# A two-layer mixer block: more half pieces between the first steps of a recurrent chain, a merge moved behind two projections with its own buffer, and filler matmuls taken out

**Trace summary.** One profiled execution on the slowest core, in us unless ns is written; L12 is line 12 of the kernel. 1 busy time (PEld: TensorE's weight loads), 2 busy tenths in 40 slices (PEclk: granted clock), 3 DMA queues, 4 the chain that ended last, 5 costly groups with the idle time before them and its releaser, 6 DMA issues.

```text
span 1942.9 us, 34150 instructions
## 1 busy us (share of the span) xinstructions
PE 1882.1 (97%) x14477; PEld 1737.7 (89%) x14477; DVE 1310.0 (67%) x1864; ACT 943.8 (49%) x1150; POOL 124.2 (6%) x82
## 2 busy tenths in 40 slices
PE   9999999999999999999999999999999999889998
PEld 9889999999988999998888888888899989789978
DVE  7975566654599647665556668989888456856563
ACT  5353345434444423444435457767756453445453
POOL 0000000000000000000100011010200001100034
PEclk9999999999999999999999999999999999999999
DMA  8221246455542223544545568999945333314320
GB/s 309 88 88 56 100 165 224 163 185 184 182 140 88 72 63 134 197 171 158 182 153 194 182 229 312 331 328 335 334 180 173 131 109 119 111 54 164 131 88 23
DMA packets 52679, 321.84 MB, mean 166 GB/s; under 512 B 6320, under 2 KB 9648, under 8 KB 19760
## 3 DMA queue, kind: packets, MB, share of 16 engines
q1 hardware_dynamic: 52096, 317.76, 46.5%
q10 hardware_dynamic: 432, 1.90, 0.3%
HBM read 317.01 MB, written 1.05 MB: 164 GB/s over the span
## 4 chain that ended last, share of the span: by engine, by line
PE 78%; DVE 14%; ACT 4%; issue 3%; POOL 0%; DVEq 0%; ACTq 0%; POOLq 0%
PE b L383 77%; DVE s_arena L399 5%; DVE s_ring_lo L501 3%; ACT s_wh L408 2%; PE b L2055 1%; DVE s_arena L1433 1%; DVE s_arena L2456 1%; DVE s_arena L402 0%; ACT s_arena L408 0%; ACT s_arena L405 0%; DVE s_arena L637 0%; DVE s_arena L2377 0%; DVE s_roots L399 0%; ACT s_arena L411 0%; POOL s_ring_lo L501 0%
## 5 line engine op out<-in xcount | busy, mean ns | idle before, releaser
L501 DVE TENSOR_TENSOR s_ring_lo<-s_ring,s_wh 128x2048 fp32r<-128x2048 f32 (+3 forms) x310 | 648.1, 2096 | 309.3 <-ACT s_wh L408 308.7
L408 ACT ACTIVATE s_wh<-s_ring 128x2048 fp32r<-128x2048 f32 (+3 forms) x332 | 574.1, 1732 | 253.2 <-PE b L383 249.2
L383 PE MATMUL b<-s_Hh,s_wh 128*128 128x256 f32 x1832 | 536.2, 293 | 9.2 <-DVE s_arena_r L2983 4.2
L383 PE MATMUL b<-s_Hl,s_wh 128*128 128x256 f32 x1832 | 521.6, 285 | 0.0
L383 PE MATMUL b<-s_Hh,s_ring_lo 128*128 128x256 f32 x1832 | 521.4, 285 | 0.0
L383 PEld LDWEIGHTS b<-s_Hh,s_wh 128*128 128x128 f32 x1832 | 354.5, 194 | 20.0 <-issue 10.2
L383 PEld LDWEIGHTS b<-s_Hl,s_wh 128*128 128x128 f32 x1832 | 354.8, 194 | 0.5
L383 PEld LDWEIGHTS b<-s_Hh,s_ring_lo 128*128 128x128 f32 x1832 | 354.4, 193 | 0.0
L383 PE MATMUL b<-s_wh,s_arena_r 128*128 128x512 f32 (+1 forms) x942 | 296.4, 384 | 4.5 <-DVE s_arena_r L2294 3.7
L383 PE MATMUL b<-s_arena_r,s_wh 128*128 128x256 f32 x1184 | 214.6, 282 | 4.7 <-DVE s_arena L399 1.7
L383 PEld LDWEIGHTS b<-s_wh,s_arena_r 128*128 128x128 f32 x942 | 176.0, 188 | 38.9 <-DVE s_arena_r L2294 4.9
(11 more groups left out here) (195 smaller groups left out, 1925.1 us busy)
## 6 DMA issues: line engine op xcount, KB each, us to landing
s_ring<-fixed SPq DMA_DIRECT2D x158, 1024.0 KB, 4.9
s_ring<-experts SPq DMA_DIRECT2D x96, 1024.0 KB, 5.0
s_ring<-experts SPq DMA_DIRECT2D x48, 768.0 KB, 4.4
s_ring<-fixed SPq DMA_DIRECT2D x24, 256.0 KB, 4.1
s_c<-c SPq DMA_DIRECT2D x1, 1664.0 KB, 17.6
s_ring<-fixed SPq DMA_DIRECT2D x3, 512.0 KB, 5.9
s_arena<-s_arena SPq DMA_DIRECT2D x48, 32.0 KB, 1.9
s_c<-c ACTq DMA_DIRECT2D x1, 1344.0 KB, 6.1
```

Source lines behind the costliest of these rows:

```text
L383: return e.matmul(out, l, r, start=start, stop=True, skip_group_check=True)
L408: return e.activation(out, x, ACT.Copy, scale=scale)
L501: e.tensor_tensor(l_, r_, h_.bitcast(F), SUB).then_inc(*up(engine, z % "lo", i))
```

**Old kernel.**

- median of 3, us: 1941.96
- profiled execution, us (its span): 1944.72 (1942.9)
- granted TensorE clock, mean: 0.993
- PE busy, us: 1882.1 (97%)
- PEld busy, us: 1737.7 (89%)
- DVE busy, us: 1310.0 (67%)
- ACT busy, us: 943.8 (49%)
- chain that ended last: PE 78%, DVE 14%, ACT 4%, issue 3%

**Computes.**

```python
# h = rmsnorm(x); p = h @ w_in, cut into four parts
branch 0: _rwkv7_mixer(...)            # recurrent delta rule, small low-rank products first
branch 1: _stick_breaking_mixer(...)   # attention
branch 2: _retention_mixer(...)        # rotary, chunked retention
branch 3: _conformer_conv_mixer(...)   # u_a*sigmoid(u_b), causal depthwise conv of width 31,
                                       # layernorm over channels, silu
# merged = sum over i of sigmoid(h @ w_gate[i]) * (branch_i @ w_branch[i]);  x = x + merged @ w_out
```

**Patch.** The merge of branch 3 now comes after the retention pieces rt 0 and rt 1. `cab` gets memory of its own, as rt 0 and rt 1 are now written while the convolution's result is still needed. Both engines' waits and bank numbers follow. The three `fill` calls of the mixers are gone (11 before the merge; 5 and 9 in the recurrent chain). The PLAN has the same number of each letter (52 ".", 38 K, 26 C, 14 S): K steps now stand at half pieces 3, 4, 6, 7, 9 and 11 to 43, where they stood at 2 to 39; C steps stay at half pieces 5 to 17 and 23 to 35; S steps stand at 9 and 11 to 23, where they stood at 9 to 22.

```diff
@@ loads, mix @@
         cols(f"g3{l}", w["w_gate"][l, 3], 0, 1024)
+        cols(f"rt{l}", W, 1792, 2304)
         piece(f"b3{l}", 0, w["w_branch"][l, 3])
-        cols(f"rt{l}", W, 1792, 2816)
+        for j in (2, 3):
+            piece(f"rt{l}", j, W[:, 1792 + 256 * j:2048 + 256 * j])
@@ buffers @@
-        cab = rqk
...
+        cab = rw(4, T)
@@ bulk_pe @@
+            for j in range(2):
+                yield from one("rt", j, 14 + j)
+                yield
             for f in range(4):
-                need_bank(e, l, 14 + f)
-                if f == 0:
-                    fill(e, bank_of(14), 11)
-                last = branch(3, f, f, bank_of(14 + f))
+                need_bank(e, l, 16 + f)
+                last = branch(3, f, f, bank_of(16 + f))
...
-            for j in range(2):
-                yield from one("rt", j, 18 + j)
-                yield
@@ rwkv_pe @@
             e.wait_ge(*on("a tanh", l, 1))
-            fill(e, b7, 5)
             e.wait_ge(*on("kk squares", l))
...
-            fill(e, b7, 9)
             e.wait_ge(*on("bonus", l))
@@ the order of steps @@
-        PLAN = (". .K .K .K" + " .KC" * 4 + " .KCS" * 9 + " .KS" * 5 + " .KC" * 13 + " .K" * 4 + " ." * 13).replace(" ", "")
+        PLAN = "." * 2 + ".K" * 2 + ".C" + ".KC" * 2 + ".C" + ".KCS" + ".C" + ".KCS" * 7 + ".KS" * 5 + ".KCS" + ".KC" * 12 + ".K" * 8 + "." * 9
```

More of the change, by code:

```diff
@@ L837, in bulk_act @@
                 yield
+            for j in range(2):
+                yield from out("rt", j, 14 + j, rqk[:, 2 * j:2 * j + 2, :])
+                yield
             round_branch(3)
@@ L842, in bulk_act @@
             e.wait_ge(*on("used", li[f"b3{l}", 0]))
-            for j in range(2):
-                yield from out("rt", j, 18 + j, rqk[:, 2 * j:2 * j + 2, :])
-                yield
             yield from tokens("rt", 2, 20, rv)
@@ L879, in bulk_dve @@
                     yield
+            for j in range(2):
+                rests(e, li[f"rt{l}", j])
+                yield
+                yield
             rest_branch(3)
@@ L884, in bulk_dve @@
                 e.wait_ge(*(on("used", li[f"b3{l}", 0]) if f == 3 else on("b3", l, f)))
-                stt(e, Mo, Mo, 1.0, two(bank_of(14 + f)), ADD, MUL).then_inc(*up("V", "ev", l, 14 + f))
+                stt(e, Mo, Mo, 1.0, two(bank_of(16 + f)), ADD, MUL).then_inc(*up("V", "ev", l, 16 + f))
                 if f % 2:
                     yield
-            for j in range(4):
+            for j in (2, 3):
                 rests(e, li[f"rt{l}", j])
@@ L1030, in conf_pe @@
                 bb = (b2, b)[i // 2]
-                e.wait_ge(*on("ev", l, 18 + i // 2))
+                e.wait_ge(*on("ev", l, 14 + i // 2))
                 e.wait_ge(*on("branch", l, 3))
```

**Outcome.** Change in run time: +1.2%.

The changed kernel takes 1964.37 us (median of 4, 1963.28 to 1967.21) where the kernel before took 1943.03 us beside it. The ratio is 1.0119, with a 95% interval of 1.0103 to 1.0134: about 23 us slower, where 14 us less had been predicted.

What follows compares the result with a forecast made beforehand. TensorE was taken to bound the whole span (97% busy), with VectorE setting the pace in the first recurrent steps. 6 us at the merge plus 8 in those steps made 14 us less, 1928 us, range 1918 to 1940.

Steps and rivals of the forecast that it cites:

- load falls where steps are thinned out: First recurrent steps, 60 to 100 us: fewer K steps relieve VectorE, saving 4 to 5 us a layer, 8 to 10 in both.
- Fillers: Mixers of both layers: 50 matmul records a layer leave TensorE's program, priced at 6.0 us a layer, 11.9 in both.
- The merge's wait: Convolution's end to merge: four more half pieces hide the wait, 2.6 us filler plus half a microsecond idle; 6 in both layers.
- The rival that was named: Both layers: without fillers, idle lowers TensorE's clock, half clock for 7 us each, near 1950 us; slower by over 0.3%: 0.07.

**Why the prediction was wrong.**

The kernel became about 23 us slower (ratio 1.0119), and the cause is the new order string of the steps. With that one line changed and everything else left alone, fillers included, the kernel took 1966.6 us for 1940.8 (ratio 1.0126). With the old string and all the rest of the change it took 1940.7 us for 1940.8. Of the 22.7 us by which the new string alone lengthened the span, 12.0 were idle time of TensorE and 10.7 were the same matmuls taking longer, at a lower granted clock.

**The step that failed: that load falls where steps are thinned out, and time with it.** A half piece is one step of the big projections, and a low part is VectorE's subtraction on a weight piece that ScalarE has rounded. The prediction added up VectorE's work for each half piece (3.6 us against TensorE's 2.95) and concluded that fewer recurrent steps in the stretch would take 4 to 5 us a layer of idle and filler time away from TensorE (half to two thirds of its own 9.3 us would be 4.6 to 6.2). Instead TensorE idled 9.0 of 40 us at 60 to 100 us, for 4.5 before, and VectorE's busy time at 100 to 140 us, where the load was to go, hardly changed (31.5 for 31.1 us). It never asked what now stands ahead of each step in the same engine's order. The first recurrent step moved from half piece 2 to 3, and so behind the low part of another weight piece, which waits for a rounding on ScalarE, which waits for TensorE. VectorE idled 2.95 us there and the step began at 47.5 instead of 42.8 us; TensorE, with one more half piece of 2.95 us to do, waited 4.0 us for it instead of 1.6. Busy shares of 97% had been read as a limit by load. After the change VectorE was busy 36.0 us instead of 38.8 at 60 to 100 us, and TensorE 31.0 instead of 35.5: more load on neither explains that, and the one wait followed through the rows was a round trip between the engines. The same step in the second layer shows the same 4.0 us. Putting the first step back alone gave a third of the loss back (ratio 1.0082), the first four steps two thirds (1.0042), and moving all recurrent steps one half piece later in the old kernel, with no step thinned out, cost more than the whole change (1972.2 us, ratio 1.0161).

**Fillers: their price was right and their worth wrong.** 11.9 us of matmuls were counted as mostly gained. Taken out alone they gained nothing: 1944.6 us for 1940.8, ratio 1.0018 (1.0009 to 1.0028). Where 2.6 us of filler and 0.5 us of idle had stood ahead of the merge, 3.0 us of idle stood, and behind it the merge's first matmuls took 0.77 us for 0.50, at a lower clock. These fillers stood in waits that lasted as long without them, so they cost nothing, and they kept a little of the clock.

**The merge's wait was put down to the wrong releaser.** The prediction took it that the convolution's result came late and that four half pieces would hide it. The merge waits for ScalarE's rounding of that result, and in ScalarE's order the rounding stands right ahead of the merge, behind other work that waits. With the fillers alone out the result was ready at about 137.5 us of the span, but the rounding began at 142.9, behind an exponential of the attention that waits for VectorE; so it was in the changed kernel, while with the merge moved in the old order a copy that waits for TensorE stood ahead. The four half pieces moved merge and rounding together: the wait was 3.0 us without fillers before and 1.8 us with the merge moved in the old order, 2.5 us in the changed kernel. With the buffer of its own the move is worth 3.9 us in both layers (1944.6 to 1940.7), where the move and the merge's fillers together had been predicted to give 6; all fillers out and the move together gave nothing (1940.7 us for 1940.8). In the new order, fillers kept, the kernel took 1961.5 us with the move and 1966.6 without, but single executions of the two overlap.

**The rival that was named came true, and more.** The prediction named the clock as the strongest way to a slower kernel: half clock for 7 us in each layer, which costs 7 us in both, beside waits that stay. By the mean granted clock about 16 us more were lost in the two layers together (0.993 to 0.985 over some 1950 us), by busy time 11.9 us, so about twice that. The time at half clock can be worked out from the windows of the two mixers: with 0.96 over 280 us and 0.97 over 300 it was about 22 and 18 us, with 1.00 and 0.99 before about 0 and 6. What the rival lacked is that the waits themselves grew: TensorE's idle time in the mixers went from 17.7 to 34.7 us, 5 us more than the fillers that left. And the clock fell mainly with the new order, less with the fillers' absence: with the fillers in place and the new order it was 0.985 to 0.991 in four executions, without them and with the old order 0.990 to 0.995 in ten, where the kernel before had 0.993 to 0.996.

Not settled: how much of the last third of the loss belongs to the attention's step that moved, how much to the bare half pieces and how much to the chain's later end. Nor was the clock's part isolated by a run of its own; it is read from the records. Executions of one and the same kernel go the same way: the kernel before took 1938.9 us at a clock of 0.996 and 1944.4 at 0.993.

**What to carry to other kernels.**

In a program of several engines that each walk a fixed order, price a moved step by what stands ahead of it on each engine and by what that waits for, not by the load of the stretch: one place later for the whole recurrent chain cost 32 us here. Before filler work is taken out, look whether a wait stands behind it; if so, its time stays as a wait, and the clock may pay for the idle time. And when a wait is to be hidden, find the instruction that ends it and move the others away from it: if it moves along with its reader, the wait moves too.

**What the runs showed of the hardware.**

TensorE's clock reacted to single waits of this size. Behind waits of 3.99, 3.70 and 4.28 us the next groups ran at about half speed (8 matmuls in 3.53 instead of 1.97 us). Behind shorter ones it went either way. The same wait of the kernel before, in its first and second layer, then a group of the kernel with only the new order string, and one of the kernel with all recurrent steps one half piece later:

```profile
71.85 0.66 PE L1223 MATMUL b<-s_c,s_arena 128*128 128x128 f32 x4 [2.44 <-DVE s_arena L1423]
...
582.92 1.00 PE L1223 MATMUL b<-s_c,s_arena 128*128 128x128 f32 x4 [2.44 <-DVE s_arena L1423]
...
70.11 1.98 PE L383 MATMUL b<-s_c,s_roots 128*64 128x128 f32 x16 [2.59 <-DVE s_roots L399]
...
74.50 1.13 PE L383 MATMUL b<-s_arena,s_c 128*128 128x256 f32 x4 [2.98 <-DVE s_arena L399]
```

The second of these is slow where the first is not (1.00 and 0.66 us, granted clock 0.91 and 1.00 in the 20 us around), the third is slow (1.98 us for 1.09 before), the fourth takes the 1.13 us that it took in the kernel before. So in these rows the length of the last wait alone does not tell whether the clock falls. A wait that grew from 1.6 to 4.0 us cost more than its 2.4 us: the slow group behind it added another 1.6 us (3.53 less 1.97). The profiled run of the kernel with all recurrent steps one half piece later shows less of this than the others (clock 0.990), at nearly the same idle time as the changed kernel (34.4 and 34.7 us), with waits that are more and shorter; whether that is why wasn't tried. Its other three runs had 0.984 to 0.987 and took 4 to 6 us longer.
